# Scaling of attention probabilities, RG-LRU inputs and half the queries moved from VectorE to GpSimd in a one-core hybrid decoder layer

## The chip, the cores and the metric

The kernel runs on one core of a Trainium2 chip. The metric is the device time of one execution in microseconds (us). Engines are called PE (TensorE, matrix multiplications), ACT (ScalarE), DVE (VectorE), POOL (GpSimd) and SP (SyncE, which here only issues transfers). Each engine works through its own instructions strictly in the order in which they are written; semaphores are the only link between engines.

## The reference: what is computed

One decoder layer on x of 256 tokens by 1024 channels, all float32:

```
h = rmsnorm(x); z = h @ w_in                     # one projection, cut into eleven pieces
A: xr = causal_conv(z_rx); r, i = sigmoid gates of xr (block-diagonal matmuls)
   a = exp(-8 r softplus(-lam)); u = sqrt(1 - a^2) * i * xr; h_t = a_t h_{t-1} + u_t
   y_a = (h * gelu(z_ry)) @ w_rg_out
B: q (16 heads of 64), three sets of k and v (4 groups): compressed, selected, window
   o = g0 softmax(q kc) vc + g1 softmax(q ks) vs + g2 softmax(q kw) vw    # causal, q and k normed
   y_b = o @ w_nsa_out
x = x + (sigmoid(mg0) y_a + sigmoid(mg1) y_b) @ w_o
x = x + (silu(rmsnorm(x) @ w_gate) * (rmsnorm(x) @ w_up)) @ w_down
```

At 256 tokens all four selected blocks are taken and the window covers everything, so the selected and the window branch are both plain causal attention over 256 keys.

## The kernel before

**Weights.** All large weights come as a stream of 73 slots of 1 MB (128 partitions x 2048 float32). SP loads slot i into `raw` (three buffers). ACT writes its rounded high part `w_hi` (`split_hi`, L353, 1.9 us), DVE then writes the rest `w_lo = raw - w_hi` (`split_lo`, L638, 2.3 us), and PE computes each product as three (high by high, high by low, low by high; L1032 to L1034). In iteration i of their loops ACT and DVE split slot i + 2 while PE multiplies slot i. `split_hi` needs the buffer of slot i - 1, so slot i - 1 must be done.

**Order of slots.** `ORDER` writes it out by hand: rx 0-3, kk 4-5, rg 6-7, kc 8, vc 9, qa 10-11, qb 12-13, vv 14-15, ry 16-19, rgo 20-23, mg 24-31, nso 32-35, wo 36-39, gu 40-61, dn 62-72. ACT, DVE and PE each run a Python loop over i whose body says what is issued in iteration i and in which order; that order is fixed and nothing is scheduled at run time.

**The heads.** Head h (0 to 15) is attended in iteration 16 + h, beside the slot's own products. In that iteration PE issues, ahead of the slot's 24 or 48 products: `turn_a(h-1)` (transposes of the scaled probabilities of the head before, L1140; waits for `prob_ready`), `scores(h)` (L1129, L1130), and `turn_b(h-1)` (two more transposes, L1150). After the slot's products, in even iterations, comes `values(pair)` (L1167 to L1174), which multiplies two heads' probabilities with the values into `o_bank`. DVE takes the row maxima (L743, L746), ACT the exponentials with sums (L439), DVE the reciprocals times the branch gates (L766, L767), and then, before, DVE scales the 768 columns of `prob` by four factors in four instructions (L772). After `values`, in the odd iteration that follows, ACT copies `o_bank` to `o_raw` (L421), and later in the same iteration rounds `o_raw` into the high part of `oT` (L466), and DVE subtracts for the low part (L800), between its scaling and its `split_lo`. `turn_b` of even heads waits until `o_raw` is written (`o_copied`).

**The order within an iteration** on DVE, as far as it matters: maxima of head h; in iteration 17 pieces of the compressed branch's softmax; reciprocals and scaling; in iterations 19 and 21 the product y = h * gelu and its low part (L779, L786); the low part of o (odd iterations); `split_lo`; and at the end the RG-LRU work. On ACT: copy of o; copies of the transposed probabilities (L427, L429); exponentials; gelu (iterations 19 and 21) and high part of y; high part of o; `split_hi`.

**The RG-LRU.** In iteration 12 (`RG_SQ`) DVE forms 1 - a^2 in `Dr` (which shares its memory with `xs`), norms the first half of the queries (L926), waits for ACT's square root (L559, same iteration), and multiplies `A` by it (L930). `RG_SCAN` places the two groups of four recurrences (L937, each over 128 partitions x 256 tokens) at the end of iterations 13 and 16. Iteration 15 (`W1 + 4`) begins on DVE with `kcn` (L725), the normed compressed keys, which PE transposes at the end of its iteration 15 (L1330).

**POOL** sets constants at the start, computes the ten small inverse square roots (L325), and loads x again into `xs` once y is done (L336), which is read in iteration 39.

## Time and profile before

| what | value |
|---|---|
| median of 3 runs | 505.46 us (503.51 to 505.49) |
| the profiled execution's own time | 505.49 us |
| its span in the trace | 503.8 us |
| PE busy | 488.6 us, 97% |
| DVE busy | 319.8 us, 63% |
| ACT busy | 274.0 us, 54% |
| POOL busy | 15.0 us, 3% |
| chain that ended last | PE 84%, DVE 7%, ACT 6%, issue 2% |

"Busy" is the share of the span in which an engine executed something. The chain that ended last is followed back from the last instruction, at each step to what released it, so its shares say who held up the end. The trace can also be asked for a list of who waited for whom, and for a timeline of one engine.

### The profile page before, as it was taken

To read this page: it belongs to the slowest core of one execution; us is meant where nothing else is said; L and a number is where in the kernel's file an instruction comes from. 1 tells how busy PE (TensorE), PEld (TensorE's weight loads), DVE (VectorE), ACT (ScalarE), POOL (GpSimd) and SP (SyncE) were. 2 spreads that over 40 slices of the span, in tenths; PEclk is the share of its full clock that TensorE was granted. 3 is DMA by queue.
4 is the path that set the end of the run, shared out by engine and by line. 5 is a ranking of instruction groups with operands and counts; after the bars stand their busy time and mean duration, and the time that the engine had idled before them with its cause. 6 is when DMAs were issued, how large, how long until landed. Compare 5 with 4: busy or idle time off the path is not lost.

```text
span 503.8 us, 7959 instructions
## 1 busy us (share of the span) xinstructions
PE 488.6 (97%) x3201; PEld 436.5 (87%) x3201; DVE 319.8 (63%) x482; ACT 274.0 (54%) x431; POOL 15.0 (3%) x24
## 2 busy tenths in 40 slices
PE   6999999999999989999999997999999999999997
PEld 6998998788988767888888886999999999988885
DVE  2999699788876576666754855455544555444432
ACT  5645886676467778666663437443344433353330
POOL 2000200220000000000000000000000000000000
PEclk9999999999999999999999997999999999999999
DMA  8646776424222444434254451554455554555502
GB/s 338 246 171 214 287 280 252 167 85 167 85 85 89 163 168 167 144 109 165 85 175 169 158 200 51 219 196 171 168 175 204 199 176 167 178 193 214 168 0 83
DMA packets 12545, 84.75 MB, mean 168 GB/s; under 512 B 1504, under 2 KB 1504, under 8 KB 2656
## 3 DMA queue, kind: packets, MB, share of 16 engines
q1 hardware_dynamic: 11808, 82.32, 45.2%
q0 software_dynamic: 272, 1.05, 0.6%
q10 hardware_dynamic: 432, 0.91, 0.5%
q8 instruction: 25, 0.41, 0.3%
q14 instruction: 8, 0.07, 0.0%
HBM read 83.22 MB, written 1.05 MB: 167 GB/s over the span
## 4 chain that ended last, share of the span: by engine, by line
PE 84%; DVE 7%; ACT 6%; issue 2%; DMA 1%; POOL 0%; POOLq 0%; DVEq 0%; ACTq 0%
PE bank L1032 25%; PE bank L1034 25%; PE bank L1033 25%; DVE w_lo L638 2%; ACT pbuf L439 2%; ACT w_hi L353 1%; PE bank L1295 1%; PE bank L1129 1%; DVE ast L743 1%; PE bank L1140 1%; PE bank L1167 1%; DMA xs<-x_dram 1%; PE bank L1085 1%; ACT h_hi L370 1%; ACT L456 1%
## 5 line engine op out<-in xcount | busy, mean ns | idle before, releaser
L638 DVE TENSOR_TENSOR w_lo<-raw,w_hi 128x2048 fp32r<-128x2048 f32 x73 | 167.1, 2291 | 111.4 <-ACT w_hi L353 111.0
L353 ACT ACTIVATE w_hi<-raw 128x2048 fp32r<-128x2048 f32 x73 | 139.8, 1918 | 120.9 <-PE bank L1034 120.9
L1032 PE MATMUL bank<-h_hi,w_hi 128*128 128x256 f32 x512 | 146.8, 287 | 1.1 <-DVE h_lo L685 1.1
L1033 PE MATMUL bank<-h_lo,w_hi 128*128 128x256 f32 x512 | 145.8, 285 | 0.0
L1034 PE MATMUL bank<-h_hi,w_lo 128*128 128x256 f32 x512 | 145.8, 285 | 0.0
L1032 PEld LDWEIGHTS bank<-h_hi,w_hi 128*128 128x128 f32 x512 | 99.3, 194 | 1.8 <-issue 1.7
L1033 PEld LDWEIGHTS bank<-h_lo,w_hi 128*128 128x128 f32 x512 | 99.3, 194 | 0.0
L1034 PEld LDWEIGHTS bank<-h_hi,w_lo 128*128 128x128 f32 x512 | 99.2, 194 | 0.0
L1032 PE MATMUL bank<-w_hi,h_hi 128*128 128x512 f32 x160 | 63.5, 397 | 0.0
L1034 PE MATMUL bank<-w_hi,h_lo 128*128 128x512 f32 x160 | 62.4, 390 | 0.0
L1033 PE MATMUL bank<-w_lo,h_hi 128*128 128x512 f32 x160 | 62.4, 390 | 0.0
L1032 PE MATMUL bank<-w_hi,act 128*128 128x512 f32 x152 | 59.9, 394 | 2.5 <-DVE act L786 2.5
L1034 PE MATMUL bank<-w_hi,act 128*128 128x512 f32 x152 | 59.2, 390 | 0.0
L1033 PE MATMUL bank<-w_lo,act 128*128 128x512 f32 x152 | 59.2, 389 | 0.0
L439 ACT ACTIVATE pbuf<-bank,ast 128x128 f32<-128x128 f32 (+1 forms) x64 | 26.1, 419 | 19.2 <-DVE ast L746 19.2
L1032 PEld LDWEIGHTS bank<-w_hi,act 128*128 128x128 f32 x152 | 28.5, 188 | 8.8 <-DVE act L786 3.0
L1034 PEld LDWEIGHTS bank<-w_hi,h_lo 128*128 128x128 f32 x160 | 30.0, 188 | 6.4
L1032 PEld LDWEIGHTS bank<-w_hi,h_hi 128*128 128x128 f32 x160 | 30.1, 188 | 6.2 <-issue 0.4
L1033 PEld LDWEIGHTS bank<-w_lo,h_hi 128*128 128x128 f32 x160 | 30.1, 188 | 5.8
L1034 PEld LDWEIGHTS bank<-w_hi,act 128*128 128x128 f32 x152 | 28.5, 188 | 6.1
L1033 PEld LDWEIGHTS bank<-w_lo,act 128*128 128x128 f32 x152 | 28.6, 188 | 5.7
L766 DVE RECIPROCAL ast<-ast 128x4 f32<-128x4 f32 x16 | 2.9, 178 | 27.1 <-ACT pbuf L439 27.1
(207 smaller groups left out, 538.8 us busy)
## 6 DMA issues: line engine op xcount, KB each, us to landing
raw<-stream_dram SPq DMA_DIRECT2D x73, 1024.0 KB, 4.8
w<-stream_dram SPq DMA_DIRECT2D x4, 1024.0 KB, 8.7
xs<-x_dram POOLq DMA_DIRECT2D x1, 1024.0 KB, 5.4
out_dram<-xs SPq DMA_DIRECT2D x4, 256.0 KB, 2.0
xs<-x_dram ACTq DMA_DIRECT2D x1, 512.0 KB, 5.0
xs<-x_dram SPq DMA_DIRECT2D x1, 512.0 KB, 4.8
scr<-small_dram ACTq DMA_DIRECT2D x1, 320.0 KB, 10.2
prm<-params_dram ACTq DMA_DIRECT2D x1, 58.0 KB, 7.4
```

The costliest lines, as they stand in the source:

```text
L353: sc.activation(w_hi[:, i % HL, :], raw[:, i % RAW, :], ACT.Copy).then_inc(hi_ready, 1)
L370: ins = sc.activation(h_hi[:, c, :], misc(m)[:, e * S:(e + 1) * S], ACT.Copy, scale=prm[:, gain_col + c:gain_col + c + 1])
L439: ins = sc.activation(prob[:, a:b], bank[:, off:off + b - a], ACT.Exp, bias=ast[:, 1, j:j + 1], scale=SCALE, accum_out=ast[:, 2, j:j + 1])
L456: sc.activation(B[:, 4 * v:4 * v + 4, :], B[:, 4 * v:4 * v + 4, :], ACT.Gelu_apprx_tanh).then_inc(gelu_ready, 1)
L638: ve.tensor_tensor(w_lo[:, i % HL, :], raw[:, i % RAW, :], f(w_hi[:, i % HL, :]), ALU.subtract).then_inc(lo_ready, 1)
L743: ins = ve.tensor_reduce(ast[:, 0, 2 * t:2 * t + 2], misc(m + t)[:, 0:2 * w].rearrange("p (b c) -> p b c", b=2), AX, ALU.max)
L1032: pe.matmul(out_, l_hi, r_hi, start=start, stop=False)
L1033: pe.matmul(out_, l_hi, r_lo, start=False, stop=False)
L1034: return pe.matmul(out_, l_lo, r_hi, start=False, stop=stop)
L1085: ins = pe.transpose(misc(m)[:, e * S + t * P:e * S + (t + 1) * P], src[:, t, c * P:(c + 1) * P], ident[:, :])
L1129: pe.matmul(o3, q, kt[:, g, :].rearrange("p (b c) -> p b c", b=2)[:, :, 0:w], start=n == 0, stop=n == 1)
L1140: ins = pe.transpose(misc(m)[:, b * S + t * P:b * S + (t + 1) * P], prob[:, src:src + P], ident[:, :])
```

## The change

The four scalings of each head's probabilities, the norm of the first half of the queries and the products u = sqrt(..) * gated x are issued by POOL in place of DVE. POOL's order is: inverse square root and norm of query half for each token tile, the other inverse roots, u, then the sixteen heads, with the reload of x issued after head 12 in place of before the heads. ACT takes the square root in iteration 13 in place of 12. The recurrences move from iterations 13 and 16 to 16 and 18. `o_raw` is gone: ACT rounds `o_bank` straight into `oT` at the head of the odd iteration, DVE subtracts from `o_bank` as its first work of that iteration, and `turn_b` waits for that subtraction (`o_ready`). `kcn` moves behind `split_lo` and the masked values `vcx` (L808) in DVE's iteration 15.

```diff
--- before.py
+++ after.py
@@ -70,7 +70,8 @@
 
 RG_A = FIRST["rg"] + 3
 RG_SQ = FIRST["rg"] + 6
-RG_SCAN = (FIRST["qa"] + 3, FIRST["ry"])
+RG_ROOT = RG_SQ + 1
+RG_SCAN = (FIRST["ry"], FIRST["ry"] + 2)
 
 SPLIT_LAST = {FIRST["rg"], FIRST["rg"] + 1, FIRST["qb"] + 2, FIRST["nso"] + 3, FIRST["wo"],
               FIRST["wo"] + 3, FIRST["wo"] + 4, FIRST["dn"]}
@@ -143,7 +144,6 @@
         kcn = pcT[0:64, 0, 0:P]
         kcsq = pcT[0:64, 0, P:P + 64]
         cexp = scr[:, 4096:4608]
-        o_raw = scr[:, 5504:5760]
         A = scr[:, 0:2048].rearrange("p (m s) -> p m s", m=KC)
         B = scr[:, 2048:4096].rearrange("p (m s) -> p m s", m=KC)
         C = scr[:, 4096:6144].rearrange("p (m s) -> p m s", m=KC)
@@ -212,7 +212,7 @@
         c_copied = sem("c_copied")
         c_shift, c_exp, c_ready = sem("c_shift"), sem("c_exp"), sem("c_ready")
         max_ready, scale_ready, prob_ready = sem("max_ready"), sem("scale_ready"), sem("prob_ready")
-        o_done, o_copied, o_hi, o_ready = sem("o_done"), sem("o_copied"), sem("o_hi"), sem("o_ready")
+        o_done, o_hi, o_ready = sem("o_done"), sem("o_hi"), sem("o_ready")
         sp_neg, sp_exp, sp_ready = sem("sp_neg"), sem("sp_exp"), sem("sp_ready")
         conv0, xr_ready, xr_hi, xr_lo = sem("conv0"), sem("xr_ready"), sem("xr_hi"), sem("xr_lo")
         rg_done = sem("rg_done")
@@ -329,11 +329,31 @@
                 rsqrt(NORM_K, t, 8)
             for t in range(T2):
                 rsqrt(NORM_Q0, t, 8)
+
+                u = USE["qa"] + t
+                pool.wait_ge(rs_ready, rs_count(NORM_Q0, t))
+                pool.wait_ge(acc_free[u % 4], u // 4 + 1)
+                qv = qz[:, t, 0:512].rearrange("p (h d) -> p h d", d=DH)
+                pool.tensor_tensor(qv, qv, rs_wide(NORM_Q0, t, [P, 8, DH]), ALU.mult).then_inc(qn_ready, 1)
+
             for t in range(T2):
                 rsqrt(NORM_Q1, t, 8)
             rsqrt(NORM_KC)
-            pool.wait_ge(y_lo_ready, 4)
-            pool.dma_start(xs[:, :, :], x.rearrange("(t p) n -> p t n", p=P)).then_inc(x_again, 16)
+            pool.wait_ge(root_ready, 1)
+            pool.memset(Dr[:, :, 0:1], 0.5).then_inc(pool_chain, 1)
+            pool.wait_ge(pool_chain, 6)
+            for v in range(2):
+                pool.tensor_tensor(A[:, 4 * v:4 * v + 4, :], A[:, 4 * v:4 * v + 4, :], Dr[:, 4 * v:4 * v + 4, :],
+                                   ALU.mult).then_inc(u_ready, 1)
+            for h in range(HEADS):
+                pool.wait_ge(scale_ready, h + 1)
+                for j, (a, b) in enumerate(((0, 128), (128, 256), (256, 512), (512, 768))):
+                    ins = pool.tensor_scalar(prob[:, a:b], prob[:, a:b], ast[:, 4, j:j + 1], 1.0, ALU.mult, ALU.mult)
+                ins.then_inc(prob_ready, 1)
+                if h == 12:
+
+                    pool.wait_ge(y_lo_ready, 4)
+                    pool.dma_start(xs[:, :, :], x.rearrange("(t p) n -> p t n", p=P)).then_inc(x_again, 16)
             for t in range(T2):
                 rsqrt(NORM_X1, t, 1)
 
@@ -416,9 +436,7 @@
                 if h >= 3 and h % 2 == 1 and h <= HEADS + 1:
                     pair = (h - 3) // 2
                     sc.wait_ge(o_done, pair + 1)
-                    if pair >= 1:
-                        sc.wait_ge(o_ready, pair)
-                    sc.activation(o_raw, o_bank, ACT.Copy).then_inc(o_copied, 1)
+                    sc.activation(oT[:, pair, 0, :], o_bank, ACT.Copy).then_inc(o_hi, 1)
                 if 1 <= h <= HEADS:
                     m = MISC["att"] + 4 * (h - 1)
                     sc.wait_ge(ta_done, h)
@@ -460,10 +478,6 @@
                         for n in (2 * v, 2 * v + 1):
                             sc.wait_ge(y_ready, n + 1)
                             sc.activation(y_hi[:, 2 * n:2 * n + 2, :], A[:, 2 * n:2 * n + 2, :], ACT.Copy).then_inc(y_hi_ready, 1)
-                if h >= 3 and h % 2 == 1 and h <= HEADS + 1:
-                    pair = (h - 3) // 2
-                    sc.wait_ge(o_copied, pair + 1)
-                    sc.activation(oT[:, pair, 0, :], o_raw, ACT.Copy).then_inc(o_hi, 1)
                 if i not in SPLIT_LAST:
                     split_hi(i + AHEAD)
 
@@ -553,7 +567,7 @@
                     sc.wait_ge(w_ready, 1)
                     sc.wait_ge(asq_ready, 3)
                     sc.activation(C[:, :, :], C[:, :, :], ACT.Exp).then_inc(a_ready, 1)
-                if i == RG_SQ:
+                if i == RG_ROOT:
 
                     sc.wait_ge(asq_used, 3)
                     sc.activation(Dr[:, :, :], Dr[:, :, :], ACT.Sqrt, scale=0.25).then_inc(root_ready, 1)
@@ -720,11 +734,11 @@
 
             for i in range(NSLOT + 2):
                 h = i - HEAD0
-                if i == W1 + 4:
-                    ve.wait_ge(rs_ready, rs_count(NORM_KC))
-                    ve.tensor_scalar(kcn.rearrange("p (e d) -> p e d", e=2),
-                                     misc(MISC["kcn"])[0:64, 0:64].unsqueeze(1).broadcast_to([64, 2, DH]),
-                                     rs[0:64, NORM_KC, 0:1], None, ALU.mult).then_inc(misc_free[MISC["kcn"] % 4], 1)
+                if h >= 3 and h % 2 == 1 and h <= HEADS + 1:
+                    pair = (h - 3) // 2
+                    ve.wait_ge(o_hi, pair + 1)
+                    ve.tensor_tensor(oT[:, pair, 1, :], o_bank, f(oT[:, pair, 0, :]),
+                                     ALU.subtract).then_inc(o_ready, 1)
                 if i == HEAD0 + 1:
 
                     for t in range(T2):
@@ -767,10 +781,6 @@
                     ve.tensor_tensor(ast[:, 4, :].rearrange("p (t b) -> p t b", t=T2),
                                      ast[:, 3, :].rearrange("p (t b) -> p t b", t=T2),
                                      gates[:, :, 1:3, h], ALU.mult).then_inc(scale_ready, 1)
-                    ve.wait_ge(scale_ready, h + 1)
-                    for j, (a, b) in enumerate(((0, 128), (128, 256), (256, 512), (512, 768))):
-                        ins = ve.tensor_scalar(prob[:, a:b], prob[:, a:b], ast[:, 4, j:j + 1], None, ALU.mult)
-                    ins.then_inc(prob_ready, 1)
 
                 for v in range(2):
                     if i == FIRST["ry"] + 3 + 2 * v:
@@ -794,10 +804,6 @@
                     link(ve.tensor_tensor(cst[:, 2, :].rearrange("p (t h) -> p t h", t=T2),
                                           cst[:, 3, :].rearrange("p (t h) -> p t h", t=T2), gates[:, :, 0, :], ALU.mult))
                     ve.tensor_tensor(ex3, ex3, cst[:, 2, :].unsqueeze(2).broadcast_to([P, 32, 16]), ALU.mult).then_inc(c_ready, 1)
-                if h >= 3 and h % 2 == 1 and h <= HEADS + 1:
-                    pair = (h - 3) // 2
-                    ve.wait_ge(o_hi, pair + 1)
-                    ve.tensor_tensor(oT[:, pair, 1, :], o_raw, f(oT[:, pair, 0, :]), ALU.subtract).then_inc(o_ready, 1)
                 if i not in SPLIT_LAST:
                     split_lo(i + AHEAD)
                 if i == FIRST["vv"] + 1:
@@ -880,6 +886,12 @@
                                      .broadcast_to([P, 8, 4, 16]),
                                      f(hidv_hi).rearrange("p (c j n) -> p c j n", c=8, j=4),
                                      ALU.subtract).then_inc(misc_free[m % 4], 1)
+                if i == W1 + 4:
+                    ve.wait_ge(rs_ready, rs_count(NORM_KC))
+                    ve.tensor_scalar(kcn.rearrange("p (e d) -> p e d", e=2),
+                                     misc(MISC["kcn"])[0:64, 0:64].unsqueeze(1).broadcast_to([64, 2, DH]),
+                                     rs[0:64, NORM_KC, 0:1], None, ALU.mult).then_inc(misc_free[MISC["kcn"] % 4], 1)
+
                 r = i - FIRST["rx"] - 2
                 if 0 <= r < 4:
                     ve.wait_ge(xr_hi, r + 1)
@@ -918,17 +930,6 @@
                         ve.wait_ge(asq_ready, e + 1)
                         ve.scalar_tensor_tensor(out=Dr[:, a:b, :], in0=buf, scalar=1.0, in1=Dr[:, a:b, :],
                                                 op0=ALU.add, op1=ALU.mult).then_inc(asq_used, 1)
-                    for t in range(T2):
-                        ve.wait_ge(rs_ready, rs_count(NORM_Q0, t))
-                        u = USE["qa"] + t
-                        ve.wait_ge(acc_free[u % 4], u // 4 + 1)
-                        qv = qz[:, t, 0:512].rearrange("p (h d) -> p h d", d=DH)
-                        ve.tensor_tensor(qv, qv, rs_wide(NORM_Q0, t, [P, 8, DH]), ALU.mult).then_inc(qn_ready, 1)
-                    ve.wait_ge(root_ready, 1)
-                    link(ve.memset(Dr[:, :, 0:1], 0.5))
-                    for v in range(2):
-                        ve.tensor_tensor(A[:, 4 * v:4 * v + 4, :], A[:, 4 * v:4 * v + 4, :], Dr[:, 4 * v:4 * v + 4, :],
-                                         ALU.mult).then_inc(u_ready, 1)
                 for v in range(2):
                     if i == RG_SCAN[v]:
                         ve.wait_ge(a_ready, 1)
@@ -1145,7 +1146,7 @@
                 m = MISC["att"] + 4 * h + 3
                 wait_misc_free(pe, m)
                 if h >= 2 and h % 2 == 0:
-                    pe.wait_ge(o_copied, h // 2)
+                    pe.wait_ge(o_ready, h // 2)
                 for b, src in ((0, 384), (1, 640)):
                     ins = pe.transpose(misc(m)[:, b * P:(b + 1) * P], prob[:, src:src + P], ident[:, :])
                 ins.then_inc(tb_done, 1)
```

## Rows read from the trace of the kernel before

**Rows 1.** PE's waits: who for whom, us in total, times, longest.
```profile
PE bank L1032 <- DVE act L786: 2.5, 2, 1.7
...
PE bank L1140 <- DVE pbuf L772: 1.5, 3, 0.5
```

**Rows 2.** PE timeline: start us, us, line, tiles, count, [idle before <- releaser].
```profile
119.37 0.27 PE L1330 MATMUL bank<-ident,pcT 64*128 64x64 f32 x1
...
139.00 0.66 PE L1140 MATMUL bank<-ident,pbuf 128*128 128x128 f32 x4 [0.47 <-DVE pbuf L772]
...
150.27 0.38 PE L1150 MATMUL bank<-ident,pbuf 128*128 128x128 f32 x2
...
158.83 0.50 PE L1032 MATMUL bank<-w_hi,act 128*128 128x512 f32 x1 [0.83 <-DVE act L786]
...
166.96 0.66 PE L1140 MATMUL bank<-ident,pbuf 128*128 128x128 f32 x4 [0.51 <-DVE pbuf L772]
...
168.41 0.38 PE L1150 MATMUL bank<-ident,pbuf 128*128 128x128 f32 x2
...
177.54 0.50 PE L1032 MATMUL bank<-w_hi,act 128*128 128x512 f32 x1 [1.68 <-DVE act L786]
...
250.40 0.66 PE L1140 MATMUL bank<-ident,pbuf 128*128 128x128 f32 x4
...
251.84 0.38 PE L1150 MATMUL bank<-ident,pbuf 128*128 128x128 f32 x2
```

**Rows 3.** DVE timeline, the stretch of iterations 15 and 16.
```profile
116.22 0.34 DVE L725 TENSOR_SCALAR pcT<-bank,rs 64x128 f32<-64x128 f32 x1
116.48 2.27 DVE L638 TENSOR_TENSOR w_lo<-raw,w_hi 128x2048 fp32r<-128x2048 f32 x1
118.68 1.27 DVE L808 TENSOR_TENSOR vcx<-bank,bd 128x512 f32<-128x512 f32 x2
```

**Rows 4.** DVE timeline, iterations 16 to 19.
```profile
130.65 2.43 DVE L937 TENSOR_TENSOR_SCAN xs<-scr 128x256 f32<-128x256 f32 x4
...
141.01 2.28 DVE L638 TENSOR_TENSOR w_lo<-raw,w_hi 128x2048 fp32r<-128x2048 f32 x1
...
148.50 2.29 DVE L638 TENSOR_TENSOR w_lo<-raw,w_hi 128x2048 fp32r<-128x2048 f32 x1 [0.79 <-ACT w_hi L353]
150.71 1.01 DVE L743 TENSOR_REDUCE ast<-bank 128x2 f32<-128x256 f32 x2
```

**Rows 5.** DVE timeline, low part of o, and heads 4, 5 and 14.
```profile
158.69 0.42 DVE L800 TENSOR_TENSOR act<-scr,act 128x256 fp32r<-128x256 f32 x1
...
165.90 1.01 DVE L772 TENSOR_SCALAR pbuf<-pbuf,ast 128x128 f32<-128x128 f32 x4
167.21 2.29 DVE L638 TENSOR_TENSOR w_lo<-raw,w_hi 128x2048 fp32r<-128x2048 f32 x1 [0.30 <-ACT w_hi L353]
169.42 1.01 DVE L743 TENSOR_REDUCE ast<-bank 128x2 f32<-128x256 f32 x2
...
247.56 1.01 DVE L772 TENSOR_SCALAR pbuf<-pbuf,ast 128x128 f32<-128x128 f32 x4
```

**Rows 6.** ACT timeline, end of iteration 19.
```profile
157.96 0.40 ACT L466 ACTIVATE act<-scr 128x256 fp32r<-128x256 f32 x1
158.26 1.90 ACT L353 ACTIVATE w_hi<-raw 128x2048 fp32r<-128x2048 f32 x1
```

**Rows 7.** POOL's groups by line and shape: busy us, mean ns, idle before.
```profile
L325 POOL TENSOR_TENSOR rs<-ms,half 128x1 f32<-128x1 f32 x2 | 1.1, 560 | 128.9 <-DVE ms L993 128.9
...
L307 POOL TENSOR_SCALAR_AFFINE_SELECT maskf<-maskf 128x256 f32<-128x256 f32 x1 | 0.4, 409 | 0.0
...
L303 POOL TENSOR_SCALAR_AFFINE_SELECT ident<-ident 128x128 f32<-128x128 f32 x1 | 0.3, 294 | 0.2 <-POOL half L301 0.2
```

**Rows 8.** Line 325 from 91 to 98 us: ns min/median/max, first and last start.
```profile
L325 POOL TENSOR_TENSOR rs<-ms,half x2: 1637/1688/1740, 92.7 to 94.3; 128x8 f32<-128x8 f32 x2
```

**Rows 9.** DVE timeline beside the second of those two.
```profile
94.44 0.69 DVE L919 SCALAR_TENSOR_TENSOR xs<-pcT,xs 128x512 f32<-128x512 f32 x1
```

## The prediction, made before the changed kernel ran

> **What bounds the kernel now.** I read the page first: PE is busy 97% of the span, so DVE's 63% alone says nothing; only stretches in which PE stands still can be won, or made longer. The list of waits shows PE standing still for DVE inside the attention part in two ways: 2.5 us for the low part of y and 1.5 us for scaled probabilities [rows 1]. The two stalls of y are 0.83 and 1.68 us; the three of the scaling are 0.47, 0.51 and again 0.5 us (head 6 repeats the pattern of head 4) [rows 1, 2]. That is 4.0 us, all between 139 and 186 us, and it is the most that a lighter DVE can give back. Last I read the timelines of DVE and ACT over that stretch, for what limits it. There each head is a ring: exponentials (ACT), `split_hi` (ACT), `split_lo` (DVE), maxima of the next head (DVE), exponentials again. The reader is to see in it that `split_lo` starts 0.30 us after the scaling is over, and starts then because ACT has just delivered `w_hi` [rows 5]. The scaling of 1.01 us sits in a gap in which DVE would wait for ACT anyway. Taking it from DVE doesn't shorten the ring.
>
> **The change part by part.** All times below are on the clock of the profiled execution before; a shift is how much later a thing comes.
>
> The work taken from DVE in iterations 12 and 13 (query norm, u, first recurrences) lies where PE has no wait in rows 1's list, so it gives nothing. On POOL u has until the first recurrence at 130.65 [rows 4]; POOL's last inverse root before it is the one that kcn uses at 116.22 [rows 3], so 14 us lie between, up to 7 for each of u's two instructions. PE's own work covers that, and if the cover were gone the recurrences would be late by what is over. The norm of the query half is read an iteration later on PE, the square root by u alone, and x, loaded after head 12, only in iteration 39, seven slots on: nothing for each.
>
> **kcn** goes behind `split_lo` and vcx. Without it `split_lo` starts at 116.22 and not 116.48; vcx starts at 118.42; its 1.27 us end at 119.7, kcn's 0.34 at 120.0 [rows 3]. PE transposes it at 119.37 [rows 2]: a stall of 0.7 us. What follows on ACT and DVE has other work first, so I carry 0 to 0.7 us on their ring and take 0.35.
>
> **Scaling on POOL.** POOL has no such row. The nearest are its affine selects, also one input and one output: 0.294 us for 128 columns and 0.409 for 256 [rows 7], so four take 2 x 0.294 + 2 x 0.409 = 1.4 us. From the other side, 0.56 us of fixed cost as in the smallest power [rows 7] plus 0.9 ns per column (the slope between the two selects) gives 4 x 0.56 + 0.7 = 2.9 us. I take 1.4, with 0.1 for the extra hop: 0.5 us later than DVE's 1.01. Below DVE's time it can hardly be. Head 1: the scaling comes 0.35 + 0.5 late, and PE, which could go on at 138.53 (139.00 less its 0.47) plus kcn's 0.7, starts at about 139.7 with 0.5 idle.
>
> **The recurrences.** Iteration 16 has four before and after. Iteration 18 gains four, 2.43 us [rows 4], between its `split_lo` and iteration 19's maxima. Ahead of it DVE gains once: in iteration 17 the compressed softmax, not ACT, holds `split_lo` (141.01, no wait in its row), so 0.9 less scaling minus the 0.35 puts the ring at -0.56. Then `split_lo` of iteration 18 runs at 147.95 in place of 148.50, ends 150.15, the recurrences end 152.6, and only then comes the low part of o, 0.42 us [rows 5], which now stands ahead of the maxima. It is done at 153.0. PE's `turn_b` stood at 150.27 [rows 2] and would be at 150.97; it now waits for that low part, until 153.1: a stall of 2.1 us. Queued behind it on PE are all 48 products of slot 19. The maxima start at 152.95 in place of 150.71 [rows 4]: the ring is 2.25 late.
>
> **From there the ring carries its lateness.** y's low part comes 2.25 later than 158.83, at 161.1; PE itself, free at 158.0 before (158.83 less 0.83), is 2.8 later, at 160.8, so it idles 0.25. In an odd iteration ACT no longer rounds o ahead of `split_hi` (0.30 between starts, rows 6), so the ring falls to +1.95. Head 4's scaling ends at 166.9 + 1.95 + 0.5, at 169.35, and PE, free at 166.45 + 2.25 = 168.7, idles 0.6. Then `split_lo` at 167.21 + 1.95 ends with the next start at 171.35; low part of o to 171.8; `turn_b`, at 168.41 + 2.3 = 170.7 by itself, waits 1.15 us more. The maxima come 2.3 later than 169.42 [rows 5]. y's second stall: the low part 2.3 later than 177.54, PE ready at 175.86 + 3.45: 0.55 idle. Head 6 repeats head 4: 0.6 and 1.15.
>
> **Sum.** PE's idle after: 0.7 + 0.5 + 2.1 + 0.25 + 0.6 + 1.15 + 0.55 + 0.6 + 1.15 = 7.6 us; before 4.0. Net +3.6 us, call it 3.5. After head 7 PE limits again: from the end of `values` (PE's start on `turn_a`, 250.40) to `turn_b` (251.84) are 1.44 us [rows 2], in which ACT's 0.40 and DVE's 0.42 for o fit [rows 5, 6], and head 14's scaling is over 1.8 us before PE wants it (247.56 + 1.01 against 250.40, rows 2, 5), so 0.5 us more is hidden. The sum hardly depends on POOL's price: up to about 2.2 us for four, `turn_b`'s wait for o swallows it; at 2.9 us heads 3, 5 and 7 each pay up to 0.7, +2 us. With the profiled execution's own 505.49 us (the median of runs is 505.46, the same) this gives 509.0 us, 0.7% slower.
>
> **A port that POOL and DVE may share.** One row bears on it: of two equal powers the second took 1740 ns against 1637, and it started at 94.3 just before a boundary between DVE instructions that read two tiles (94.44) [rows 8, 9]. The 0.1 us fits a wait until that boundary, and shows no longer one. The Trainium skill says (SBUF — State Buffer, section "SBUF: two separate sides") that a DVE instruction with two SBUF inputs and a POOL instruction that reads SBUF take one port pair as an exclusive lock for the whole instruction. By that rule the last quarter of a scaling that hasn't begun when `split_lo` begins waits all of it; by the small row alone, nothing happens.
>
> **The rivals.**
>
> *The last piece of the scaling is shut out by `split_lo`.* From the start of scaling to that of `split_lo` are 1.31 us [rows 5]. At the selects' pace the last piece begins about 1.0 us in, just ahead. If POOL takes over about 1.9 us for four and DVE keeps it out, the scaling ends at 169.5 + 0.4 in place of 166.9, 3.0 us late. Against a slack of 1.8 us that is 1.2 us a head, for 14 heads 17 us with the terms above partly inside: about 522 us. For it speaks how narrow the window is, against it the selects' pace.
>
> *u holds the port ahead of kcn.* Two multiplications of 1024 columns on POOL fall beside DVE's other query norm and `split_lo` of iterations 14 and 15. From rows a 1024-column select would take 0.18 + 1024 x 0.9 ns = 1.1 us; one of them in DVE's way puts kcn that much later, both 2.2 us: 509.0 + 1.1 to 2.2, about 510.7 us. The Trainium skill's GPSIMD Engine Reference (section "Elementwise — side-by-side cycle accounting") gives 4497 ns for a two-input add of 2048 columns; as an estimate that is 2.3 us for each u, and 511 to 513 us.
>
> *The relief wins (faster).* If the ring isn't closed as I read it, so that a DVE instruction less brings `split_lo` and the maxima forward by the 1.01 us a head, the recurrences in iteration 18 are paid back within two or three heads and the 4.0 us of stalls go, all but the first: about 502 us. It decides where `w_hi` is ready before the reciprocals are done; [rows 5] shows the contrary by 1.3 us.
>
> *The added waits are half hidden (no change).* If the low part of o gets through ahead of `turn_b` in heads 4 and 6, 2.3 us of the sum fall away: 506.7 us. For that `split_lo` would have to end over 1 us earlier.
>
> The change could also not do what it says where POOL's instruction is far slower than any row suggests; that is the first rival made worse, over 530 us.
>
> **How the numbers follow.** Forecast (507.5 to 511, 509.0 in the middle) 0.45; u on the port (510 to 513) 0.15; last piece shut out or POOL slow (514 to 530) 0.15; half hidden 0.15; faster 0.10. About 0.5% (2.5 us) is what a measurement of this kernel can tell from no change. Faster by more than that, below 502.9: 0.10. Within it, to 508.0: the half-hidden case and a little of the forecast, 0.20. Slower: 0.70. The range leaves out the fastest tenth and the far end of the slow rival: 504.5 to 518.
>
> **What would show it.** PE's list of waits: L1140 <- POOL in place of DVE with three short stalls, a new wait of L1150 for the low part of o, three times, the first near 2 us, behind the recurrences; L1330 waits 0.7 us for kcn; `split_lo` in the heads still released by `w_hi`. POOL's scalings at 0.25 to 0.45 us. The prediction is wrong if L1150 doesn't wait, or if L1140's waits run through all heads with a POOL piece of over 2 us beside `split_lo`, or if PE stands less than 4 us in the heads.

## The result, and the profile after

The changed kernel takes 513.87 us (median of 4 runs, 511.90 to 517.10) against 505.42 us for the kernel before (4 runs, 503.51 to 505.49): a ratio of 1.017, 95% interval 1.0150 to 1.0196, so 8.4 us slower. The time lies inside the range of 504.5 to 518 and on the side that was forecast, but the loss is more than twice the 3.5 us that the sum gave.

The profiled execution after took 513.41 us, its span is 511.7 us, 7.9 us over the 503.8 us before. First the page of it: engine totals, and the chain of work that ended last.

```profile
PE 490.6 (96%) x3201; PEld 437.9 (86%) x3201; DVE 307.2 (60%) x413; ACT 271.9 (53%) x423; POOL 51.3 (10%) x93
...
PE 77%; DVE 9%; ACT 9%; issue 3%; DMA 1%; POOL 0%; POOLq 0%; DVEq 0%; ACTq 0%
```

DVE lost 12.6 us of work (319.8 before) and POOL gained 36.3 (15.0 before). PE has the same 3201 matmuls and is busy 2.0 us longer (488.6 before) in a span 7.9 us longer, so the rest, 5.9 us, is time in which PE stands. Second, what it stands for (engine, line, releaser: us in total, times, longest):

```profile
PE bank L1331 <- DVE pcT L891: 3.8, 1, 3.8
PE bank L1151 <- DVE act L740: 3.5, 3, 1.5
...
PE bank L1141 <- POOL pbuf L351: 1.7, 2, 0.9
...
PE bank L1033 <- DVE act L796: 0.4, 1, 0.4
```

Against [rows 1]: the 2.5 us for y shrank to 0.4, the 1.5 us for scaled probabilities became 1.7 (now for POOL), and two waits are new. The three of `turn_b` for the low part of o were forecast; the 3.8 us at the transpose of kcn were forecast as 0.7. In PE's timeline the same stalls stand at their places:

```profile
123.27 0.37 PE L1331 MATMUL bank<-ident,pcT 64*128 64x64 f32 x1 [3.78 <-DVE pcT L891]
...
137.54 0.60 PE L1141 MATMUL bank<-ident,pbuf 128*128 128x128 f32 x4
...
144.90 0.60 PE L1141 MATMUL bank<-ident,pbuf 128*128 128x128 f32 x4
...
157.77 0.41 PE L1151 MATMUL bank<-ident,pbuf 128*128 128x128 f32 x2 [1.53 <-DVE act L740]
...
174.16 0.66 PE L1141 MATMUL bank<-ident,pbuf 128*128 128x128 f32 x4 [0.88 <-POOL pbuf L351]
...
176.72 0.41 PE L1151 MATMUL bank<-ident,pbuf 128*128 128x128 f32 x2 [0.97 <-DVE act L740]
...
184.61 0.51 PE L1033 MATMUL bank<-w_hi,act 128*128 128x512 f32 x1 [0.39 <-DVE act L796]
...
195.67 0.41 PE L1151 MATMUL bank<-ident,pbuf 128*128 128x128 f32 x2 [0.96 <-DVE act L740]
```

Set against [rows 2], each start less its own before is how late PE is. It is 3.9 us late at the transpose of kcn (123.27 against 119.37), 5.9 at `turn_a` of head 1 (144.90 against 139.00), 7.5 at `turn_b` of head 2, 7.2 and 8.3 in head 4, 7.1 at y's second half (184.61 against 177.54). In head 6 `turn_b` stood at 187.10 before, 8.6 later now, and this 8.6 stays the same to head 14. So the whole loss is made by 196 us, as the sum had it. But it already is 6.5 us at `turn_a` of head 0 (137.54 against 131.02), 2.6 more than at kcn, with no wait between the two. What lies there shows in the stretches from 120 to 131 and 131 to 139 us, the kernel before first (columns: length, busy us and instructions of PE, PE's loads, DVE, ACT, POOL; then the granted clock, DMA share, GB/s):

```profile
120.00:131.00 11.00, 11.00 (x95) 10.91 (x93) 8.49 (x16) 8.30 (x17) 0.00 (x0) 1.00 0.30 120
131.00:139.00 8.00, 7.53 (x62) 7.24 (x61) 7.47 (x21) 4.29 (x12) 0.00 (x0) 1.00 0.37 131
```

and after:

```profile
120.00:131.00 11.00, 7.73 (x41) 7.42 (x42) 7.20 (x11) 6.79 (x17) 0.00 (x0) 0.69 0.52 191
131.00:139.00 8.00, 8.00 (x69) 7.91 (x69) 7.05 (x13) 2.28 (x2) 4.12 (x4) 1.00 0.29 100
```

PE was granted a mean of 0.69 there: some 7 us at the lower of its two levels (1.2 in place of 2.4 GHz), right behind the 3.8 us in which it stood. In 11 us it issued 41 matmuls instead of 95.

Last, why kcn is late. DVE's timeline of the same stretch as [rows 3], with one earlier row:

```profile
94.49 1.55 DVE L931 SCALAR_TENSOR_TENSOR xs<-pcT,xs 128x512 f32<-128x512 f32 x1
...
109.56 3.06 DVE L729 SCALAR_TENSOR_TENSOR act<-bank,prm,act 64x512 fp32r<-64x512 f32 x4 [1.13 <-ACT act L418]
112.65 4.59 DVE L836 TENSOR_TENSOR scr<-scr,rs 128x512 f32<-128x512 f32 x2
117.16 4.48 DVE L652 TENSOR_TENSOR w_lo<-raw,w_hi 128x2048 fp32r<-128x2048 f32 x2
121.67 1.29 DVE L814 TENSOR_TENSOR vcx<-bank,bd 128x512 f32<-128x512 f32 x2
122.88 0.33 DVE L891 TENSOR_SCALAR pcT<-bank,rs 64x128 f32<-64x128 f32 x1
```

and POOL's:

```profile
94.45 1.05 POOL L337 TENSOR_TENSOR scr<-scr,rs 128x512 f32<-128x512 f32 x1
...
111.50 5.19 POOL L346 TENSOR_TENSOR scr<-scr,xs 128x1024 f32<-128x1024 f32 x2
131.97 4.12 POOL L351 TENSOR_SCALAR pbuf<-pbuf,ast 128x128 f32<-128x128 f32 x4 [15.28 <-DVE ast L781]
...
172.48 1.63 POOL L351 TENSOR_SCALAR pbuf<-pbuf,ast 128x128 f32<-128x128 f32 x4 [9.75 <-DVE ast L781]
```

The two query norms of DVE (L836) started at 112.65 and took 4.59 us. POOL's u had started at 111.50 and runs until 116.69; the norms end at 117.24, half a microsecond behind it. Both rows hold two instructions. Taken one by one (ns min/median/max, first and last start), they are:

```profile
L346 POOL TENSOR_TENSOR scr<-scr,xs x2: 2392/2618/2845, 111.5 to 113.8; 128x1024 f32<-128x1024 f32 x2
L836 DVE TENSOR_TENSOR scr<-scr,rs x2: 1782/2332/2881, 112.7 to 114.4; 128x512 f32<-128x512 f32 x2
```

The first half of u ends at 113.9 and the first norm at 114.4, the second half of u at 116.7 and the second norm at 117.2. That reads as one norm let in behind each half of u, and the second half of u held back in turn by the first norm: its 2.85 us less some 0.6 of waiting is 2.25, and the first half, which met nothing, took 2.39. `split_lo`, which started at 113.90 before the change, starts at 117.16, and kcn, now last in that chain, ends at 123.2. No wait stands in the norms' row: a DVE instruction that is kept from its operands shows as a long instruction, not as an idle engine. The row at 94.49 is a smaller case: 1.55 us beside POOL's query norm of 1.05, 0.69 before [rows 9]. The multiply-adds L729, the last of which runs beside u, have one operand in PSUM and lost nothing: 3.06 us for four, as before the change.

### The profile page after: what moved, and what is told of

Same layout as the page of the kernel before. It is cut to its first block, busy times and chain, and to the rows that moved or that the text cites. A ratio compares the mean times of both kernels' runs of the same rounds, so it can differ in the third digit from the quotient of the medians.

```text
span 511.7 us, 7944 instructions
## 1 busy us (share of the span) xinstructions
PE 490.6 (96%) x3201; PEld 437.9 (86%) x3201; DVE 307.2 (60%) x413; ACT 271.9 (53%) x423; POOL 51.3 (10%) x93
## 3 DMA queue, kind: packets, MB, share of 16 engines
q0 software_dynamic: 272, 1.05, 0.6%
HBM read 83.22 MB, written 1.05 MB: 165 GB/s over the span
## 4 chain that ended last, share of the span: by engine, by line
PE 77%; DVE 9%; ACT 9%; issue 3%; DMA 1%; POOL 0%; POOLq 0%; DVEq 0%; ACTq 0%
PE bank L1033 23%; PE bank L1035 23%; PE bank L1034 23%; DVE w_lo L652 3%; ACT w_hi L373 2%; ACT pbuf L457 2%; PE bank L1296 1%; DVE ast L757 1%; PE bank L1130 1%; PE bank L1168 1%; DMA xs<-x_dram 1%; DVE scr L836 1%; PE bank L1141 1%; DVE xs L938 1%; ACT act L418 1%
## 5 line engine op out<-in xcount | busy, mean ns | idle before, releaser
L652 DVE TENSOR_TENSOR w_lo<-raw,w_hi 128x2048 fp32r<-128x2048 f32 x73 | 169.6, 2327 | 128.7 <-ACT w_hi L373 128.4
L1035 PEld LDWEIGHTS bank<-h_hi,w_lo 128*128 128x128 f32 x512 | 98.1, 192 | 0.0
L351 POOL TENSOR_SCALAR pbuf<-pbuf,ast 128x128 f32<-128x128 f32 (+1 forms) x64 | 28.6, 467 | 119.3 <-DVE ast L781 119.3
```

The source lines that it names most:

```text
L351: ins = pool.tensor_scalar(prob[:, a:b], prob[:, a:b], ast[:, 4, j:j + 1], 1.0, ALU.mult, ALU.mult)
L652: ve.tensor_tensor(w_lo[:, i % HL, :], raw[:, i % RAW, :], f(w_hi[:, i % HL, :]), ALU.subtract).then_inc(lo_ready, 1)
L1035: return pe.matmul(out_, l_lo, r_hi, start=False, stop=stop)
```

## The experiments

Two theories stood at first for the 3.9 us at kcn and for what follows: u on POOL, sharing something with DVE, made the whole chain ahead of kcn late; or kcn's place behind `split_lo` and vcx did, whatever POOL does. A third was for the 2.6 us behind it: PE's stall brings the low clock.

The spans of runs with one granted clock (its mean over the span) are compared beside the medians, since these differ: at 0.993 the kernel before has 503.3 us (22 executions), the kernel after 510.0 (4). The mean doesn't say where in the kernel the low level fell, so such a difference can still hold some clock.

### u back on DVE

```diff
             rsqrt(NORM_KC)
-            pool.memset(Dr[:, :, 0:1], 0.5).then_inc(pool_chain, 1)
...
-                pool.tensor_tensor(A[:, 4 * v:4 * v + 4, :], A[...], Dr[...], ALU.mult).then_inc(u_ready, 1)
...
+                if i == RG_ROOT:
...
+                        ve.tensor_tensor(A[:, 4 * v:4 * v + 4, :], A[...], Dr[...], ALU.mult).then_inc(u_ready, 1)
```

> The changed kernel with u = sqrt(..) * gated x back on DVE, at the end of DVE's iteration 13; all else as changed. Theory (POOL's two u instructions keep DVE's two-input instructions off a shared port): DVE's second query norm falls from 4.59 us for two to about 1.3, kcn is ready near 120.5 in place of 122.9, PE's wait for it falls from 3.8 to about 1.2 us, and PE's clock stays up after it; the time falls from 513.4 by 2.6 (wait) and up to 2.6 (clock), to about 508.5. Rival (kcn is late because it was put behind other work, the port plays no part): the query norm stays long, the wait stays near 3.8 us, 513.

Measured: 510.53 us (8 runs), 1.0098 of before [1.0069, 1.0127]; at a clock of 0.993 the span is 508.6, 1.4 us below after, where 2.6 to 5.2 were expected. DVE's timeline:

```profile
113.53 1.29 DVE L830 TENSOR_TENSOR scr<-scr,rs 128x512 f32<-128x512 f32 x2
114.74 4.49 DVE L646 TENSOR_TENSOR w_lo<-raw,w_hi 128x2048 fp32r<-128x2048 f32 x2
119.25 1.29 DVE L808 TENSOR_TENSOR vcx<-bank,bd 128x512 f32<-128x512 f32 x2
120.46 0.33 DVE L885 TENSOR_SCALAR pcT<-bank,rs 64x128 f32<-64x128 f32 x1
```

The norms are back at 1.29 us, kcn comes 2.4 us earlier than after the change, and PE waits 1.3 us for it instead of 3.8. The chain still starts 0.9 us late (113.53; 112.65 after), because DVE now does u itself in iteration 13, waiting for the square root. So this run changes two things, and the next says which part is POOL's.

### POOL busy in the same place, without reading

u is left out; POOL fills the same tiles with a constant, three times each, so that it writes about as long as it multiplied.

```diff
             for v in range(2):
-                pool.tensor_tensor(A[:, 4 * v:4 * v + 4, :], A[:, 4 * v:4 * v + 4, :], Dr[...], ALU.mult).then_inc(u_ready, 1)
+                for k in range(2):
+                    pool.memset(A[:, 4 * v:4 * v + 4, :], 0.5).then_inc(pool_chain, 1)
+                    pool.wait_ge(pool_chain, 7 + 2 * v + k)
+                pool.memset(A[:, 4 * v:4 * v + 4, :], 0.5).then_inc(u_ready, 1)
```

> The changed kernel with u's two products on POOL replaced by three fills of the same 1024 columns each, about 1 us a piece, which read nothing; u is left out, so the recurrences run on a constant. Theory (POOL keeps DVE's two-input instructions out only while it reads SBUF): the second query norm on DVE, though beside the fills, takes 1.3 us for two as before and not 4.6; kcn is ready near 120, PE waits 0.7 to 1.2 us for it. Rival (any POOL instruction on SBUF, or POOL's load as such, slows DVE): the query norm takes over 2.5 us beside the fills.

Measured: 509.69 us (one run), span 508.0 at a clock of 0.99, where the kernel after has 511.6 (11 executions): 3.6 us less. DVE's timeline:

```profile
112.59 1.29 DVE L838 TENSOR_TENSOR scr<-scr,rs 128x512 f32<-128x512 f32 x2
...
119.53 0.33 DVE L893 TENSOR_SCALAR pcT<-bank,rs 64x128 f32<-64x128 f32 x1
```

and the first two of POOL's fills beside it, the last of which ended at 117.3:

```profile
111.42 1.97 POOL L347 MEMSET scr<- 128x1024 f32 x2
```

POOL was busy over the whole of the norms and they took 1.29 us. So it isn't POOL's being busy that lengthens DVE's instruction, but its reading. (It is one run, but the 1.29 against 4.59 us doesn't hang on its clock.) The Trainium skill says this (SBUF — State Buffer, section "Who interferes with whom"): DVE with two SBUF inputs contends with a POOL instruction that reads SBUF and not with one that only writes, and DVE with at most one SBUF input, outside its two-port modes, contends with neither. This case agrees in all three: 4.59 us beside u, 1.29 beside fills, 3.06 unchanged for the multiply-adds with one input in PSUM. Semaphores are thus not the only link between these two engines. PE's wait for kcn is 0.5 us here, and that is the price of kcn's new place alone; the prediction had 0.7.

### kcn back ahead of `split_lo`

```diff
                 h = i - HEAD0
+                if i == W1 + 4:
+                    ve.wait_ge(rs_ready, rs_count(NORM_KC))
+                    ve.tensor_scalar(kcn.rearrange("p (e d) -> p e d", e=2), ...
...
-                if i == W1 + 4:
...
```

> The changed kernel with kcn back at the head of DVE's iteration 15; u stays on POOL. Theory: the query norm still takes 4.6 us, but kcn then stands right behind the split of slot 16 and is ready near 119.7; PE waits about 0.5 us, the clock stays up, about 507.8. Rival (the lateness comes through something other than kcn's place, for instance the splits themselves): PE stands as long at another instruction, 512 to 514.

Measured: 511.03 us (4 runs), 1.0103 [1.0059, 1.0147]; 509.3 at 0.993, 0.7 below after and far from the 507.8 expected. PE's timeline:

```profile
119.82 0.27 PE L1330 MATMUL bank<-ident,pcT 64*128 64x64 f32 x1 [0.39 <-DVE pcT L739]
...
123.22 1.22 PE L1129 MATMUL bank<-act 128*128 128x512 f32 x2 [1.75 <-DVE vcx L819]
```

The wait for kcn is gone to 0.4 us, and in its place PE waits 1.75 us at the scores of head 0, for vcx, which frees their bank. A chain that is late shows at whichever of its ends PE needs first; moving kcn chooses the end and leaves the lateness.

### Both undone

u on DVE and kcn back, the two edits above together.

> The changed kernel with both u on DVE and kcn back at the head of iteration 15. Theory (terms add up: o and recurrences +3.2, scaling +1.2, by spans at equal granted clock): no wait for kcn over 0.5 us, the rest as in the run with u on DVE; +4.4 us, 509.5 to 510. Rival (the wait for kcn was hidden by the stalls behind it): as with u on DVE alone, 510.5.

Measured: 509.51 us (4 runs), 1.009 [1.006, 1.0119]; 507.6 at 0.993, 2.4 below after. No wait for kcn or vcx is left. PE's list:

```profile
PE bank L1150 <- DVE act L739: 3.9, 3, 1.9
PE bank L1140 <- POOL pbuf L345: 3.1, 3, 1.4
```

These two and 0.4 us for y are 7.4 us, against 4.0 in the kernel before [rows 1]; `turn_a` of head 1 alone stands 1.4 of them, because PE comes there earlier without a wait for kcn. So what is left, the scaling on POOL, the path of o and the recurrences, adds 3.4 us of standing, where the forecast without its 0.7 for kcn had 2.9. PE is 4.2 us late at the end: 0.8 us more than the waits add, which the list of waits doesn't show (PE needs some 0.15 us more to be under way again after each wait of `turn_b`, three times, and the rest lies in smaller gaps). Of the 6.7 us at a clock of 0.993, 4.3 are these edits and 2.4 are u and kcn's place (three executions here, four after). At 0.987 there is one execution here, 508.7: by it the shares are 3.3 and 3.7. So u and kcn's place cost 2.4 to 3.7 us.

### PE kept busy in the stall

36 transposes of the identity stand ahead of PE's wait for kcn.

```diff
+                    wait_acc_free(pe, u)
+                    for _ in range(36):
+                        pe.transpose(acc(u)[:, 0:P], ident[:, :], ident[:, :])
                     wait_misc_read(pe, MISC["kcn"])
-                    wait_acc_free(pe, u)
```

> The changed kernel with 36 transposes of the identity (unused results) on PE ahead of the wait for kcn, so that PE works through that wait instead of standing still. Theory (the stall makes the granted clock fall, and the slots after it run at half speed): the time that kcn is late stays, but the granted clock stays at 1.00 from 119 to 135 and the 2.6 us by which PE falls back further between 123 and 137 go: about 510.8. Rival (PE falls back there for another reason, such as late scores or weights): no change, 513.4.

Measured: 514.10 us (4 runs), 1.0162 [1.0116, 1.0208], and a span of 512.1 at a clock of 0.99 (3 executions) where after has 511.6: no gain. The two stretches:

```profile
120.00:131.00 11.00, 11.00 (x94) 10.67 (x93) 8.20 (x14) 7.26 (x17) 0.00 (x0) 1.00 0.52 192
131.00:139.00 8.00, 8.00 (x56) 7.81 (x55) 6.63 (x11) 2.28 (x3) 1.64 (x4) 0.79 0.34 125
```

PE is busy for all of the 11 us and the clock there is full. From kcn to head 0 PE now takes 12.1 us, against 14.3 after and 11.6 before, so most of the 2.6 us there were indeed the low clock. But from 134 to 138 the clock is at the lower level, with no stall ahead of it, and the time didn't change. The theory that the stall brings the low clock falls as it stood: the filling moved the low stretch and made it shorter. With u on DVE it lies at 133 to 136 us, although the clock was expected to stay up, and it is also in runs where PE doesn't stand from 118 us on (below).

### The path of o, and the recurrences, put into the kernel before

The first has only the new path of o (ACT rounds it straight from its bank, DVE subtracts from there, `turn_b` waits for that); the second also moves the recurrences to iterations 16 and 18.

```diff
-                        sc.wait_ge(o_ready, pair)
-                    sc.activation(o_raw, o_bank, ACT.Copy).then_inc(o_copied, 1)
+                    sc.activation(oT[:, pair, 0, :], o_bank, ACT.Copy).then_inc(o_hi, 1)
...
-                    pe.wait_ge(o_copied, h // 2)
+                    pe.wait_ge(o_ready, h // 2)
...
-RG_SCAN = (FIRST["qa"] + 3, FIRST["ry"])
+RG_SCAN = (FIRST["ry"], FIRST["ry"] + 2)
```

> The kernel before with the path of o alone changed: ACT rounds o straight from the bank, DVE subtracts as the first work of the odd iteration, turn_b waits for it. Theory (turn_b now stands behind split_lo): three waits of turn_b, about 0.9, 1.5 and 1.5 us less what the ring gains (0.3 us per odd head), in exchange the stalls for y shrink; net about +1 us, 506.5. Rival (the path costs nothing without the recurrences): no turn_b wait, 505 or less since ACT has 8 instructions less.

> The kernel before with two parts of the change only: o rounded straight from the bank with turn_b waiting for its low part, and the recurrences in iterations 16 and 18. Theory (the recurrences stand ahead of o's low part and of the maxima in a closed ring of ACT and DVE): turn_b waits three times for DVE's L800-like subtraction, 1.5 us first and 1 us twice, the ring is 1.5 to 2.5 us late, about +2.7 us, 508. Rival (the scaling on POOL makes these stalls): no turn_b wait over 0.5 us and 505 to 506.

Measured: with o alone 507.41 us (10 runs), 1.0024 [1.0002, 1.0046]; with both 509.45 (9 runs), 1.0077 [1.005, 1.0103]. At 0.993 the spans are 504.9 and 506.8: 1.6 us for the path of o, and 1.9 more for the recurrences (two executions each). PE's list with o alone, then with both:

```profile
PE bank L1145 <- DVE act L720: 2.9, 2, 1.4
```
```profile
PE bank L1145 <- DVE act L720: 4.3, 3, 1.4
```

The waits of `turn_b` in heads 4 and 6 (1.4 us each) are there without the recurrences; the move of these adds the one in head 2.

### The recurrences moved alone, in the kernel after and in the one before

In the kernel after they go from iterations 16 and 18 to 15 and 16:

```diff
-RG_SCAN = (FIRST["ry"], FIRST["ry"] + 2)
+RG_SCAN = (FIRST["vv"] + 1, FIRST["ry"])
```

> The changed kernel with the recurrences at the end of iterations 15 and 16 in place of 16 and 18. Theory (the four recurrences in iteration 18 stand in the closed ring of ACT and DVE): the first wait of turn_b, 1.5 us, shrinks below 0.5, the ring is some 2 us earlier through heads 3 to 7, and about 2 us of the 6.8 us (spans compared at the same granted clock) come back: about 511.5. Rival (the ring is late through o's low part and POOL's scaling alone): waits and time as in the changed kernel, 513.5.

Measured: 511.96 us (4 runs), 1.0113 [1.0078, 1.0147]; at a clock of 0.987 the span is 510.3 (3 executions), where after has 512.4 (13): 2.1 us less. The one execution at 0.993 has 508.9, 1.1 less. The wait of `turn_b` in head 2 is gone, as it should be:

```profile
PE bank L1151 <- DVE act L740: 1.9, 2, 1.0
```

In the kernel before the second four go from iteration 16 to 15, one slot earlier, with `RG_SCAN = (FIRST["qa"] + 3, FIRST["vv"] + 1)`:

> The kernel before with the second group of recurrences moved one iteration forward, from the end of iteration 16 to the end of iteration 15; nothing else. Theory (in iteration 16 its 2.4 us stand in the ring, ahead of the compressed softmax and the maxima; in iteration 15 DVE waits for scores anyway for 1.1 us): the ring starts 1.5 to 2.4 us earlier, the stalls of turn_a and y shrink by 2 to 4 us in all, 501.5 to 503.5. Rival (the maxima of head 0 and the keys' low part become late by as much): no gain, 505.

Measured: 504.96 us (10 runs), 1.0006 [0.9982, 1.003]: no difference, where 2 to 4 us less were expected, though PE is 1.1 us earlier from head 4 on in the profiled execution. The span at 0.993 is 503.1 against 503.3, so most of what the heads gain is given back in what follows them; one place is PE's wait for `h_lo`, 1.6 us in place of 1.1.

### Scaling alone on POOL, in the kernel before

```diff
+            for h in range(HEADS):
+                pool.wait_ge(scale_ready, h + 1)
+                for j, (a, b) in enumerate(((0, 128), (128, 256), (256, 512), (512, 768))):
+                    ins = pool.tensor_scalar(prob[:, a:b], prob[:, a:b], ast[:, 4, j:j + 1], 1.0, ...)
...
-                        ins = ve.tensor_scalar(prob[:, a:b], prob[:, a:b], ast[:, 4, j:j + 1], None, ALU.mult)
```

> The kernel before with only the scaling of the probabilities on POOL (1.63 us for four there, against 1.01), and the reload of x after head 12. Theory (the scaling sat in a gap where DVE waits for w_hi): split_lo isn't a bit earlier; PE waits about 0.7 us more at each of the three turn_a stalls, partly given back at y; +0.7 us, 506. Rival (a lighter DVE shortens the ring): stalls for y shrink, 503 to 504.

Measured: 506.84 us (10 runs), 1.0027 [1.0006, 1.0047], so 1.4 us slower by the ratio (the medians, 506.84 and 505.16, differ by 1.7). DVE's timeline in head 4, where [rows 5] had the scaling of 1.01 us and `split_lo` of 2.29:

```profile
167.60 0.17 DVE L774 TENSOR_TENSOR ast<-ast,gates 128x4 f32<-128x4 f32 x1
169.12 2.51 DVE L645 TENSOR_TENSOR w_lo<-raw,w_hi 128x2048 fp32r<-128x2048 f32 x1 [1.35 <-ACT w_hi L360]
```

This is the prediction's first reading, made visible: with the scaling gone DVE stands 1.35 us where it stood 0.30, `split_lo` waits for `w_hi` as before and comes no earlier, and PE waits 1.2 us for POOL in heads 4 and 6 instead of 0.5 for DVE. `split_lo` is 0.2 us longer, beside POOL's last piece.

### How near the last piece of the scaling is to being shut out

A fifth POOL instruction of 128 columns (0.37 us, into a tile that nobody reads) goes ahead of the four.

```diff
                 pool.wait_ge(scale_ready, h + 1)
+                pool.tensor_scalar(pext[:, :], ident[:, :], ast[:, 4, 0:1], 1.0, ALU.mult, ALU.mult)
```

> The changed kernel with a fifth piece of POOL work (128 columns of another tile, 0.37 us, result unused) ahead of each head's four scalings. Theory (the last piece must begin before split_lo, else it waits all of it): the last 256-column piece misses the window, the four scalings are over some 2.4 us later than in the changed kernel and not 0.4, turn_a waits in most heads, 10 to 25 us more: 523 to 538. Rival (POOL and DVE only slow each other a little): scalings 0.4 us later, at most +1 us, 514.5.

Measured: 529.17 us (one run), 15.3 over the median after. Its clock was 0.98, at which the one execution after has a span of 515.4 against 527.4 here, so about 12 us of it are the fifth piece. POOL and DVE in head 4:

```profile
172.14 0.37 POOL L351 TENSOR_SCALAR pext<-ident,ast 128x128 f32<-128x128 f32 x1 [9.40 <-DVE ast L783]
172.49 3.66 POOL L353 TENSOR_SCALAR pbuf<-pbuf,ast 128x128 f32<-128x128 f32 x4
```
```profile
173.40 2.40 DVE L654 TENSOR_TENSOR w_lo<-raw,w_hi 128x2048 fp32r<-128x2048 f32 x1 [1.35 <-ACT w_hi L375]
```

Four pieces take 3.66 us instead of 1.63, and PE's wait for them becomes the largest of its list:

```profile
PE bank L1143 <- POOL pbuf L353: 13.8, 7, 3.3
```

The first rival was wrong for the change and right in its mechanism for this: four pieces are over 2.0 us after the scaling's release (0.37 + 1.63), just above its threshold of 1.9, and the last is shut out. Its sum was about right too, though not its parts: it had 17 us from 1.2 in each of 14 heads, and PE stands 13.8 us in seven. In the kernel after, head 4's scaling starts at 172.48 and `split_lo` at 173.74 (2.50 us, in place of 2.29). The first three pieces take 0.375 + 0.375 + 0.48 = 1.23 us, so the last begins at about 173.71, some 0.03 us ahead of `split_lo`; heads 6 to 15 have the same distance. In head 0 it doesn't get in: the four take 4.12 us there (131.97, in POOL's timeline above), beside a `split_lo` at 132.72.

### A version that is faster than both

The kernel before, with its real stalls treated where they arise. y's low part is late (2.5 us, [rows 1]) since gelu, y's product, its rounding and its subtraction stand in one iteration on the ring. Here ACT does gelu at the end of the iteration before, DVE's product stands behind the maxima, in the time in which DVE waits for the exponentials, and o's rounding goes behind `split_hi` with its subtraction in the next iteration. The second four recurrences are in iteration 15. Several things move at once here, and no run takes them apart.

```diff
+                if i not in SPLIT_LAST:
+                    split_hi(i + AHEAD)
                 if h >= 3 and h % 2 == 1 and h <= HEADS + 1:
...
                     sc.activation(oT[:, pair, 0, :], o_raw, ACT.Copy).then_inc(o_hi, 1)
-                if i not in SPLIT_LAST:
-                    split_hi(i + AHEAD)
...
+                    if i == FIRST["ry"] + 2 + 2 * v:
...
+                        sc.activation(B[:, 4 * v:4 * v + 4, :], B[...], ACT.Gelu_apprx_tanh).then_inc(gelu_ready, 1)
...
+                            ve.tensor_tensor(A[:, 2 * n:2 * n + 2, :], Dr[...], B[...], ALU.mult).then_inc(y_ready, 1)
+                if h >= 4 and h % 2 == 0 and h <= HEADS + 2:
+                    pair = (h - 4) // 2
...
+                    ve.tensor_tensor(oT[:, pair, 1, :], o_raw, f(oT[:, pair, 0, :]), ALU.subtract)...
```

> The kernel before with the second recurrences in iteration 15; gelu one iteration earlier (at the end of ACT's 18 and 20); y's product on DVE right behind the maxima; o's high part rounded behind split_hi and its low part in the next iteration behind the maxima. Theory (gelu with its table loads, y and o stand in the ring ahead of split_hi; behind it, or in DVE's wait for the exponentials, they cost nothing): the waits for y (2.5 us) and most of those of turn_a go, 2 to 4 us faster, 501.5 to 503. Rival (the table loads cost the ring the same wherever they stand): no difference, 505.

Measured: 501.78 us (8 runs, 500.21 to 504.06), 0.9945 of before [0.9921, 0.9969], and 2.4% under after; at 0.993 the span is 499.9 against 503.3. DVE's timeline in head 4:

```profile
166.98 1.29 DVE L752 TENSOR_TENSOR scr<-xs,scr 128x512 f32<-128x512 f32 x2
170.45 0.18 DVE L777 RECIPROCAL ast<-ast 128x4 f32<-128x4 f32 x1 [2.18 <-ACT pbuf L439]
```

y's product of 1.29 us runs in what was DVE's wait for the exponentials, and 2.18 us of that wait are still left. Of PE's waits inside the heads one of 0.3 us remains:

```profile
PE bank L1150 <- ACT scr L421: 0.3, 1, 0.3
```

Of the forecast ceiling of 4.0 us for this stretch the run gets 3.4.

## Why the prediction came out as it did

Its terms, PE's standing in us, against the trace after:

| Place | forecast | measured |
|---|---|---|
| kcn | 0.7 | 3.8 |
| `turn_a`, head 1 | 0.5 | 0 |
| `turn_b`, head 2 | 2.1 | 1.5 |
| y, first half | 0.25 | 0 |
| `turn_a`, head 4 | 0.6 | 0.9 |
| `turn_b`, head 4 | 1.15 | 1.0 |
| y, second half | 0.55 | 0.4 |
| `turn_a`, head 6 | 0.6 | 0.85 |
| `turn_b`, head 6 | 1.15 | 1.0 |
| sum | 7.6 | 9.4 |
| less 4.0 before | 3.6 | 5.4 |

**The step that failed is kcn.** The prediction looked for what u on POOL could delay behind u (the recurrences, 14 us later) and priced kcn by its new place alone. It cost the work beside u at nothing. In truth POOL reads for 5.2 us from 111.5 on, beside DVE's two-input norms, and these are the head of kcn's chain: they took 4.59 us in place of 1.29, and `split_lo` behind them started 3.3 us late. The price of the place alone was sound: 0.5 us where POOL only writes, 0.7 forecast. The other 3.3 us are the port. In the span at equal clock u and kcn's place are worth 2.4 us at 0.993 (3.7 by the one execution at 0.987), less than the wait, since a stall at kcn spares PE the one at `turn_a` of head 1 (1.4 us with both undone, none after).

**It was a rival with a size taken from the wrong row.** "u holds the port ahead of kcn" was in the text with 0.15, at 1.1 to 2.2 us from the pace of a select with one input. POOL's two-input instruction took 1046 ns for 512 columns, and 2392 for 1024 where nothing held it back; with the second half of u, which waited for a norm, the mean is 2618. The Trainium skill's GPSIMD Engine Reference (section "Elementwise — side-by-side cycle accounting") has 4497 ns for 2048 columns, from which the prediction's own estimate was 2.3 us for each u and 511 to 513 us in all. The trace agrees with that price, and the sum by it was the nearer of the two.

**Scaling.** 1.4 us were taken for four pieces, 1.63 measured (0.375 and 0.48 us against 0.294 and 0.409 for the selects). The terms of `turn_a` in heads 4 and 6 are larger by 0.25 to 0.3 each, about what POOL's 1.63 is over 1.4, and those of `turn_b`, which takes up what `turn_a` leaves, smaller by 0.2. That `turn_b` swallows POOL's price held.

**Recurrences and o.** Right in place, cause and number of waits. The first is 1.5 instead of 2.1 us: the low part of o was done at 157.6, 4.6 us later than forecast, and PE, free at 156.2, was 5.3 us later than forecast. That nothing is lost after head 7 held exactly: PE's lateness is 8.6 us from 196 us to head 14.

**The clock was no term at all.** In the profiled execution 2.6 us between kcn and head 0 come with half speed: of the 8.6 us by which PE is late from head 6 on, 5.4 are standing, 2.6 this, and some 0.6 restarts and small gaps. Over all executions: at equal clock the change costs 6.7 us (0.993) and 7.0 (0.987 against 0.986). The medians differ by 8.4, and the rest, some 1.6 us, is that the changed kernel was granted less: 31 of its 35 executions had 0.99 or less and none more than 0.993, where the kernel before had 18 of 54 at 0.99 or less and 14 at 0.999 or 1.0. Why the changed kernel gets the lower clock more often is open. The stall at kcn is not shown to be the cause: filled with work it brought nothing.

So of the 4.9 us by which the loss exceeds the forecast, about 3.2 remain at equal clock (6.7 less 3.5) and about 1.7 are clock. By the run with both undone, u and kcn's place make 1.7 of the 3.2 at 0.993 (2.4 less the 0.7 forecast) and the rest of the change 1.4 (4.3 for 2.9), of which 0.8 are restarts and small gaps that the prediction had at nothing. The split is rough: by the one execution at 0.987 nearly all of the excess is u and kcn (3.7 for 0.7, and 3.3 for 2.9), and a part of each can be where the low clock fell.

**Rivals.** "The relief wins" fell: with the scaling taken from DVE alone, `split_lo` is released by `w_hi` as before and the time is 0.3% longer. "Half hidden" fell: all three waits of `turn_b` came. "The last piece shut out" holds in head 0 only; in heads 4 and 6 to 15 it is missed by about 0.03 us.

## What to carry to other kernels

Work moved to an idle engine has two prices: its own duration there, and what it lengthens on the engine it was to relieve; look at every two-input DVE instruction that runs in the time of the moved one, and at whose chain it heads. Price a POOL instruction from rows with the same number of inputs, and keep its end well clear of the next long DVE instruction: here 0.37 us more made 12 us. And before an engine is relieved, find the work on it that ends a wait: here that was not the scaling or the recurrences but y's product, and a version that moves it into DVE's own idle time, with o's rounding and the recurrences moved as well, is 0.5% faster.

## What the runs showed of the hardware beyond that

- A blocked DVE or POOL instruction shows as a long one, without an idle gap: norms of 1.8 and 2.9 us instead of 0.65, POOL's 256-column scaling up to 2972 ns instead of 480, `split_lo` 2.50 to 2.58 instead of 2.29. Total busy time of an engine then counts waiting as work.
- Executions of one unchanged program differ in granted clock. For the kernel before, medians of the span are 501.7 us at 0.999 to 1.0 (14 executions), 503.3 at 0.993 (22), 503.8 at 0.99 (5) and 505.4 at 0.986 (13): 3.7 us between the ends, as much as the whole forecast. Half a per cent can be told here only between executions of equal clock.
- Where the low level falls matters as much as how long it lasts. The profiled execution before has it from 308 to 318 us, and PE is busy only 7.04 of the 10 us from 306 to 316; the one after has it at 122 to 130 us, where every microsecond of PE counts. With the recurrences and the path of o alone it fell at 130 to 138 us, with PE busy without a gap from 120 on:

```profile
120.00:131.00 11.00, 11.00 (x92) 10.91 (x90) 8.39 (x16) 8.39 (x17) 0.00 (x0) 0.96 0.29 118
131.00:139.00 8.00, 8.00 (x44) 7.81 (x44) 7.47 (x21) 4.19 (x12) 0.00 (x0) 0.62 0.37 131
```

What decides where it falls, no run here shows.
